# State-space stage: the order of turning and multiplying around a two-half scan

**Trace summary.** One profiled execution on the slowest core, in us unless ns is written; L12 is line 12 of the kernel. 1 busy time (PEld: TensorE's weight loads), 2 busy tenths in 40 slices (PEclk: granted clock), 3 DMA queues, 4 the chain that ended last, 5 costly groups with the idle time before them and its releaser, 6 DMA issues. The chain is left out here.

```text
span 2382.0 us, 32849 instructions
## 1 busy us (share of the span) xinstructions
PE 2141.6 (90%) x13512; PEld 1807.2 (76%) x13512; DVE 867.7 (36%) x1680; ACT 712.9 (30%) x1485; POOL 531.8 (22%) x506
## 2 busy tenths in 40 slices
PE   6694969987998899976679999999999999999998
PEld 4453635545554567754479999999999999999997
DVE  1647001104442677735541111545313413412424
ACT  2420300002331577743342223333202312311313
POOL 0280000011111566431212222212222221221220
PEclk8876779998999799987889999999999999999999
DMA  8102152315441332235731111311111111111121
GB/s 328 16 1 50 65 116 40 116 37 202 167 177 28 88 85 64 59 134 224 296 120 51 45 45 45 110 43 43 47 45 45 45 45 45 45 45 45 45 62 73
DMA packets 212868, 201.48 MB, mean 85 GB/s; under 512 B 37326, under 2 KB 194998, under 8 KB 204064
## 3 DMA queue, kind: packets, MB, share of 16 engines
q1 hardware_dynamic: 200926, 131.40, 18.9%
q0 software_dynamic: 9216, 67.11, 7.4%
q10 hardware_dynamic: 2578, 0.88, 0.2%
HBM read 177.62 MB, written 21.58 MB: 84 GB/s over the span
## 5 line engine op out<-in xcount | busy, mean ns | idle before, releaser
L2122 PE MATMUL ps<-tail,tail 128*128 128x356 f32 (+2 forms) x2304 | 755.9, 328 | 9.6 <-POOL tail L2520 9.6
L2124 PE MATMUL ps<-tail,tail 128*128 128x356 f32 (+2 forms) x2304 | 750.0, 326 | 0.0
L2123 PE MATMUL ps<-tail,tail 128*128 128x356 f32 (+2 forms) x2304 | 748.1, 325 | 0.0
L2122 PEld LDWEIGHTS ps<-tail,tail 128*128 128x128 f32 x2304 | 435.1, 189 | 12.3 <-POOL tail L2520 9.8
L2520 POOL TENSOR_TENSOR tail<-tail,tail 128x1024 fp32r<-128x1024 f32 x96 | 232.3, 2420 | 936.2 <-ACT tail L2367 936.2
L2123 PEld LDWEIGHTS ps<-tail,tail 128*128 128x128 f32 x2304 | 435.1, 189 | 2.5
L2124 PEld LDWEIGHTS ps<-tail,tail 128*128 128x128 f32 x2304 | 435.3, 189 | 0.0
L2367 ACT ACTIVATE tail<-tail 128x1024 fp32r<-128x1024 f32 x96 | 101.1, 1053 | 319.5 <-PE ps L2124 314.3
L2551 DVE SCALAR_TENSOR_TENSOR tail<-ps,mod,tail 128x346 f32<-128x346 f32 (+2 forms) x120 | 68.7, 573 | 344.3 <-PE ps L2124 335.0
L1625 POOL TENSOR_SCALAR pr<-pr,row_reciprocals,gT 128x640 f32<-128x640 f32 (+7 forms) x128 | 98.7, 781 | 115.8 <-DVE row_reciprocals L1744 114.2
L1259 PE MATMUL ps<-xT,w1T 128*128 128x512 f32 (+1 forms) x288 | 120.8, 576 | 0.0
(11 more groups left out here) (441 smaller groups left out, 2681.5 us busy)
## 6 DMA issues: line engine op xcount, KB each, us to landing
tail<-in_w_ff SPq DMA_DIRECT2D x64, 512.0 KB
wada_late<-in_w_ada SPq DMA_DIRECT2D x32, 512.0 KB, 4.0
wada<-in_w_ada SPq DMA_DIRECT2D x4, 2048.0 KB, 11.7
tail<-in_w_in SPq DMA_DIRECT2D x16, 512.0 KB
x_keep<-xT SPq DMA_DIRECT2D x1, 4224.0 KB
h_keep<-hT SPq DMA_DIRECT2D x1, 4224.0 KB
tail<-x_keep SPq DMA_DIRECT2D x1, 4224.0 KB, 13.0
xrow<-in_x_prompt SPq DMA_DIRECT2D x8, 512.0 KB, 6.7
```

The costliest lines, as they stand in the source:

```text
L2122: pe.matmul(out, whi[:, kw, :], xlo(kx), start=(i == 0), stop=False)
L2123: pe.matmul(out, wlo[:, kw, :], xhi(kx), start=False, stop=False)
L2124: mm = pe.matmul(out, whi[:, kw, :], xhi(kx), start=False, stop=(i == n - 1))
```

**Old kernel.**

| | us |
|---|---|
| median of 3 runs | 2383.9 |
| lowest and highest | 2379.55 and 2388.23 |
| profiled execution, its time | 2383.85 |
| profiled execution, its span | 2382.0 |
| TensorE (PE) matmul busy, whole span | 2141.6 (90%) |
| VectorE (DVE) busy | 867.7 (36%) |
| ScalarE (ACT) busy | 712.9 (30%) |
| GpSimd (POOL) busy | 531.8 (22%) |

**Reference program.**

```python
u = (rms_norm(x) * (1 + scale) + shift) @ w_in[:, U0:U0 + 512]    # 32 groups of 16 channels
lam_bar = exp(lam * dt)                                           # 64 complex states a group
b_bar   = (lam_bar - 1) / lam * B
s[t]    = lam_bar * s[t - 1] + b_bar @ u[t]                       # the scan over the tokens
y[t]    = real(C @ s[t]) + d * u[t]
z       = gelu(y)
o_ssm   = z * sigmoid(z @ w_glu)
```

**Change tried.** Six of the eleven input batches (`U_FIRST`, the groups 0 to 17) and the four table batches of the first half (0, 1, 4, 5) are turned first, then `inputs(0)` runs; the other five input batches and four table batches follow it. ScalarE copies in the same order. The tables lie 16 columns further on in the memory of `Sre` and `Sim`, so that those of the second half do not overlap the states of the first half, and VectorE waits for the four table batches of each half. In a batch of inputs, the turns of the prompt part stand together and then those of the samples. The addition of the diagonal to the lags moves from behind the first half's scan to the second half, between its multiplies and its scan.

```diff
--- before.py
+++ after.py
@@ -406,7 +406,7 @@
         Sre = sb("Sre", [P, NJ, E1])
         Sim = sb("Sim", [P, NJ, E1])
 
-        Gre, Gim = (m[:, :, :].rearrange("p j n -> p (j n)")[:, 0:NJ * LC * SI].rearrange("p (j k i) -> p j k i", k=LC, i=SI)
+        Gre, Gim = (m[:, :, :].rearrange("p j n -> p (j n)")[:, NJ:NJ + NJ * LC * SI].rearrange("p (j k i) -> p j k i", k=LC, i=SI)
                     for m in (Sre, Sim))
         H8 = NJ // 2
         M = sb("M", [P, H8, E1])
@@ -449,6 +449,8 @@
         ident = e.ident
         NU = LC + TS
         NG3 = -(-SG // 3)
+        U_FIRST = -(-SG // 6)
+        G_ORDER = (0, 1, 4, 5, 2, 3, 6, 7)
         bank = e.bank
 
         @block.sync
@@ -555,29 +557,28 @@
                     turn_parameters()
 
             pe.wait_ge(S["u_kept"], NU)
-            for b in range(NG3):
+
+            def turn_inputs(b):
                 if b >= 2:
                     pe.wait_ge(S["u_turned_kept"], b - 1)
-                for g in range(3 * b, min(3 * b + 3, SG)):
+                gs = range(3 * b, min(3 * b + 3, SG))
+                for g in gs:
                     o = (g - 3 * b) * (NCH + NSEQ)
                     pe.transpose(bank[6 + b % 2][:, o:o + NCH], U[:, g, :, :].rearrange("p k i -> p (k i)"), ident[:, :])
+                for g in gs:
+                    o = (g - 3 * b) * (NCH + NSEQ)
                     mm = pe.transpose(bank[6 + b % 2][:, o + NCH:o + NCH + NSEQ], Us[:, g, :, :].rearrange("p k i -> p (k i)"),
                                       ident[0:NSEQ, 0:NSEQ])
                 mm.then_inc(S["u_turned"], 1)
 
-            pe.wait_ge(S["g_ready"], 1)
-            for b in range(8):
-                if b >= 2:
-                    pe.wait_ge(S["g_kept"], b - 1)
-                elif b == 0:
-                    pe.wait_ge(S["u_turned_kept"], NG3)
+            def turn_table(n):
+                if n % 4 >= 2:
+                    pe.wait_ge(S["g_kept"], n - 1)
                 for q in range(4):
-                    x = 4 * b + q
+                    x = 4 * G_ORDER[n] + q
                     Gx = (Gre, Gim)[x // NJ]
-                    mm = pe.transpose(bank[6 + b % 2][:, q * P:(q + 1) * P], Gx[:, x % NJ, :, :].rearrange("p k i -> p (k i)"), ident[:, :])
-                    if q == 3:
-                        mm.then_inc(S["g_turned"], 1)
-
+                    mm = pe.transpose(bank[6 + n % 2][:, q * P:(q + 1) * P], Gx[:, x % NJ, :, :].rearrange("p k i -> p (k i)"), ident[:, :])
+                mm.then_inc(S["g_turned"], 1)
 
             def inputs(half):
                 for ci in range(2):
@@ -588,8 +589,20 @@
                                            ET[:, ci, j, 64 * h:64 * h + 64], UT[:, 2 * j + h, 0:NCH], start=True, stop=True)
                 mm.then_inc(S["inputs_done"], 1)
 
+            for b in range(U_FIRST):
+                turn_inputs(b)
+            pe.wait_ge(S["g_ready"], 1)
+            pe.wait_ge(S["u_turned_kept"], U_FIRST)
+            for n in range(4):
+                turn_table(n)
+            pe.wait_ge(S["g_kept"], 4)
+            inputs(0)
+            for b in range(U_FIRST, NG3):
+                turn_inputs(b)
+            pe.wait_ge(S["u_turned_kept"], NG3)
+            for n in range(4, 8):
+                turn_table(n)
             pe.wait_ge(S["g_kept"], 8)
-            inputs(0)
             pe.wait_ge(S["tables_ready"], 1)
             for b in range(4):
                 if b >= 2:
@@ -708,16 +721,26 @@
                     act.activation(mag[:, :, :], mag[:, :, :], ACT.Exp).then_inc(S["exp_done"], 1)
                     act.wait_ge(S["angles_ready"], 1)
                     act.activation(trig[:, :, :, :], ang[:, :, :, :], ACT.Sin, scale=PI2).then_inc(S["trig_done"], 1)
-            for b in range(NG3):
+            def keep_turned(b):
                 g0, g1 = 3 * b, min(3 * b + 3, SG)
                 act.wait_ge(S["u_turned"], b + 1)
                 act.activation(UT[:, g0:g1, :], bank[6 + b % 2][:, 0:(g1 - g0) * (NCH + NSEQ)].rearrange("p (g n) -> p g n", g=g1 - g0),
                                ACT.Copy).then_inc(S["u_turned_kept"], 1)
-            for b in range(8):
-                act.wait_ge(S["g_turned"], b + 1)
-                x = 4 * b
-                act.activation(ET[:, x // NJ, x % NJ:x % NJ + 4, :], bank[6 + b % 2][:, :].rearrange("p (q m) -> p q m", q=4), ACT.Copy)\
+
+            def keep_table(n):
+                act.wait_ge(S["g_turned"], n + 1)
+                x = 4 * G_ORDER[n]
+                act.activation(ET[:, x // NJ, x % NJ:x % NJ + 4, :], bank[6 + n % 2][:, :].rearrange("p (q m) -> p q m", q=4), ACT.Copy)\
                    .then_inc(S["g_kept"], 1)
+
+            for b in range(U_FIRST):
+                keep_turned(b)
+            for n in range(4):
+                keep_table(n)
+            for b in range(U_FIRST, NG3):
+                keep_turned(b)
+            for n in range(4, 8):
+                keep_table(n)
             act.wait_ge(S["u_turned"], NG3)
             for x in range(8):
                 b, h = x // 2, x % 2
@@ -846,10 +869,10 @@
             link(tt(dI[:, :, :], dT[:, :].unsqueeze(2).to_broadcast([SI, SG, SI]),
                     ident[0:SI, 0:SI].unsqueeze(1).to_broadcast([SI, SG, SI]), ALU.mult))
             dve.wait_ge(S["rotations_ready"], 1)
-            dve.wait_ge(S["g_turned"], 8)
             for half in range(2):
                 j0 = half * H8
                 jj = slice(j0, j0 + H8)
+                dve.wait_ge(S["g_turned"], 4 * half + 4)
                 link(dve.tensor_copy(M[:, :, :], mag[:, jj, LC].unsqueeze(2).to_broadcast([P, H8, E1])))
                 link(dve.memset(M[:, :, 0], 0.0))
                 link(dve.memset(Sre[:, jj, 0], 0.0))
@@ -868,6 +891,9 @@
                     link(tt(b, br, ri, ALU.mult))
                     link(tt(sr, sr, a, ALU.add))
                     link(tt(si, si, b, ALU.subtract))
+                if half:
+                    dve.wait_ge(S["lags_kept"], 8)
+                    tt(hall[:, :, 0, :], hall[:, :, 0, :], dI[:, :, :], ALU.add).then_inc(S["lags_ready"], 1)
                 Mf = M[:, :, :].rearrange("p j n -> p (j n)")
                 for s in (Sre, Sim):
                     f = s[:, jj, :].rearrange("p j n -> p (j n)")
@@ -880,9 +906,6 @@
                 link(tt(sr, sr, t1[:, :, :], ALU.subtract))
                 tt(si, si, t0[:, :, :], ALU.add).then_inc(S["states_scanned"], 1)
                 dve.wait_ge(S["states_scanned"], half + 1)
-                if half == 0:
-                    dve.wait_ge(S["lags_kept"], 8)
-                    tt(hall[:, :, 0, :], hall[:, :, 0, :], dI[:, :, :], ALU.add).then_inc(S["lags_ready"], 1)
             dve.wait_ge(S["sample_inputs_done"], 1)
 
             p4r = pr[:, :, TS].unsqueeze(1).to_broadcast([P, NSEQ, NJ])
```

**Outcome.** New time over old: 0.9946, so faster.

The kernel takes 2368.14 us (median of 6 runs, 2366.34 to 2373.52) where the kernel before, beside it, takes 2384.14 us (2379.55 to 2388.23). The ratio is 0.9946, 95% interval 0.9932 to 0.996: between 9.5 and 16.2 us of 2384 are gone. The profiled execution of after took 2373.52 us with a span of 2371.7 us, and was the longest of the six.

The account below looks back on a forecast made before the run. VectorE was taken to set the end, its scan's start bounded by GpSimd's rotations: first multiply 10.5 us earlier, minus 0.7 us for the diagonal addition, net 9.8 us. It predicted 2374 us, within 2368.5 to 2380.

Parts of the forecast that it names:

- The first half's products would end near 169.2: Ahead of the scan: six of eleven input and four of eight table batches, about 14.4 us, then 3.8 us of products.
- GpSimd's rotations, ending at 170.3: Second condition for the scan: its setup, 1.1 us, shares a buffer with them; first multiply near 171.5, 10.5 us earlier.
- The deferred turns and the lag products fit under the first half: TensorE's deferred 12.8 us and the lag products run while VectorE works on the first half, 182.06 to 204.76 before.
- The moved diagonal addition costs 0.7 us: On VectorE, the addition leaves a place with a 4.33 us wait behind it for one with none: minus 0.7.
- The Toeplitz loads might hold up the output products by up to 2 us: Loads wait for the addition, near 208; at worst they end at 226, where the rest is ready at 224.
- The net of 9.8 us lies ahead of work that only moves: The gain is 9.8 us, ahead of the stages that follow, which were taken only to move.
- the way to slower: Output stage: clock kept at 0.5 makes 33.0 us into 44, kernel near 2390 us; chance of slower 0.05.

**Why the prediction was near, and which step of it failed.**

The main cause of the gain is that VectorE's scan starts 10.3 us earlier, because only about half of TensorE's turns now stand ahead of the first half's products. From the first turned input to the first scan multiply the kernel before takes 30.9 us and the changed kernel 20.6 us, in both traces of each. With TensorE's clock held up into the output stage, by 22 added products in the gap ahead of it that nothing reads, the kernel before takes 2372.35 us and the changed one 2362.23 us: 10.1 us apart (known to some 5 us, with seven and four runs).

Point by point:

- *The first half's products would end near 169.2, and GpSimd's rotations, ending at 170.3, would then set the start, near 171.5.* The start is right, the products' end 2 us too late. The products ended at 167.2, the rotations at 170.9, the first multiply started at 172.2; its setup was released by GpSimd. The products came earlier than forecast because a batch of inputs in the grouped order, its prompt turns together and then its sample turns, took 1.25 us and not 1.82. That saving was left out of the sum, and where only part of the batches is turned first (the split) it is hidden: with the old order in a batch and all else changed, the scan still started 20.6 us after the first turn. Without the split it is seen: the kernel before with only the grouped order in its batches started the scan 24.4 us after the first turn, against 30.9 us.
- *The deferred turns and the lag products fit under the first half.* Right: the lag products ended near 181.6, and TensorE then waited 11.6 us for the first scan.
- *The moved diagonal addition costs 0.7 us.* Nearly so, for the net is smaller: the stretch from the first multiply to the output products grew by 0.36 us, from 51.81 to 52.17. The addition displaced the scan by 0.61 us, and the second half's first multiply came 0.27 us sooner after the first half's.
- *The Toeplitz loads might hold up the output products by up to 2 us.* They did not: they were issued from 208.41, and the first output product followed the turns of the last states without a wait.
- *The net of 9.8 us lies ahead of work that only moves.* This step failed. The output stage did not only move. It took 32.4 and 34.0 us in two traces of the kernel before and 27.9 and 24.9 us in two of the changed one, with the same matmuls, since TensorE ran the first 20.5 and 24 us of it at half clock before and 10.6 and 3.5 us after. The measured ratio of 0.9946 is 12.9 us, and the medians differ by 16.0; the 3 to 6 us beyond the schedule's 10 fit what this clock gave, 4.5 us of the stage in the first pair of traces and 9.1 in the second. The prediction had named the clock of this stage only as the way to slower, and held it equal in its sum. That the clock is worth this time is shown: held up by the added products, the stage took 23.4 us in both kernels, and the kernel before became 9.5 us faster, though TensorE did more work.

So the predicted 2374 us has the mechanism and its size right for the schedule, and is 6 us above the first median of 2368.14 us, which lies 0.4 us below the stated range; by the ratio, 2371 us is inside it.

What stays open is why the clock rose earlier. In six traces it rose 3.5 to 10.6 us into the output stage where the inputs had been turned in the grouped order, and 20.5 to 24 us into it where they had not. The turned inputs lie more than 50 us ahead of this stage, executions of one kernel differ by up to 7 us, and three traces of either kind do not exclude chance. The Trainium skill, "TensorE: Matmul & The Clock Gate", in its part 1 on the clock gate, says that the throttled clock is the default, that activity releases it, and that the number of products that run cold varies between runs of one kernel. The traces agree on the default and on the variation: 0.50 to 0.53 through the gap without matmuls, and 3.5 and 10.6 us at 0.50 in two executions of the same program. Activity alone does not tell when the clock rises here: in the kernel before it stayed at 0.50 through the first 20.5 and 24 us of unbroken TensorE work in this stage.

**What to carry to other kernels.**

When the start of a chain on one engine has two conditions, a change that brings one of them forward gains only up to the other: here turning only part of the batches first brought the scan forward by 10.4 us, the grouped order within a batch by 6.5, and both together by 10.4. Where TensorE comes out of a gap, price the stage behind the gap at both levels of its clock, for the same 385 matmuls took between 23.4 and 34.0 us. Products that nothing reads can hold the clock over such a gap, provided that they end before it does: in the kernel before, 22 of them gained about 9 us by the medians and 40 lost 6.

**What the runs showed of the hardware.**

The clock can stay at its lower level for long under unbroken TensorE work: in the kernel before it was 0.50 (1.2 GHz) for the first 20.5 and 24 us of an output stage in which TensorE was busy throughout, and then 1.00 (2.4 GHz). The windows of the first of these traces, the gap ahead, two pieces at the lower level and the rest:

```profile
213.00:233.00 20.00, 0.00 (x0) 0.00 (x0) 19.23 (x23) 0.00 (x0) 2.88 (x1) 0.52 0.56 111
233.87:244.00 10.13, 10.13 (x53) 8.19 (x52) 0.84 (x2) 0.97 (x2) 0.00 (x0) 0.50 0.68 281
244.00:254.00 10.00, 10.00 (x55) 8.13 (x56) 0.00 (x0) 1.20 (x3) 0.00 (x0) 0.50 0.39 164
255.00:266.30 11.30, 11.30 (x275) 8.79 (x273) 0.00 (x0) 2.17 (x4) 0.00 (x0) 1.00 0.01 1
```

It can also fall under work: in three of the four kernels with added products in the gap it went to 0.50 for some 3 us soon after the products had begun, with TensorE busy without a break (in the changed kernel with 22 of them the mean of the gap was 0.92).

The order of small turns counts on TensorE as well: three turns of 128 rows, each followed by a turn of 8 rows, took 1.82 us, and the same six with like beside like took 1.25 us, both at 0.50.
